# Out projection in plain float32 and a reordered tail, in a hybrid streaming encoder step

## The diff under test

- Out multiplies in plain float32, one `matmul` a block from `raw` and `omix`: the splits of Out's weights and of the mixed tile go, and GpSimd splits no weights any more. The weight slots of the FFN are counted on from Out's (`raw_slot`), and its units 0 to 3 are loaded once the last group's inverse is done.
- The tail's order: convolution and SSM group first, attention group last. In the attention loop `state_output(1)` and `y_out(1)` come one step earlier or more, GELU one step earlier; the gates and the first group's row come ahead of the last attention product.
- The sampled frames of the attention group's four tiles are picked by one product and one reduction (`pick_heads`) instead of four pairs.
- Each group's row has a bank of its own (`row_b = bank[3:7]`), and Out has three accumulators (`OUT_BANKS`), with the first half of three units ahead of their second halves.

```diff
 def raw_slot(n):
-    return n % RAW if n < DEEP_FROM else (n - DEEP_FROM) % DEEP_RAW
+    return n % RAW if n < DEEP_FROM else (n - DEEP_FROM + RAW) % DEEP_RAW
...
-GROUP_SUMS = ("sum_a2", "sum_b", "sum_silu", "sum_c")
+GROUP_SUMS = ("sum_a2", "sum_silu", "sum_c", "sum_b")
...
-    out_b, norm_b, own_b, head_b, row_b = bank[3:5], bank[5], bank[5], bank[7], bank[5:7]
+    out_b, norm_b, own_b, head_b, row_b = (bank[7], bank[3], bank[4]), bank[5], bank[5], bank[7], bank[3:7]
...
-    MIXED = (2, 3, 4, 5, 0, 1, 6, 7)
+    MIXED = (0, 1, 6, 7, 2, 3, 4, 5)
...
@@ SyncE
-        for n in range(NZ + RAW, DEEP_FROM + RAW):
+        sp.wait_ge(s_stored, 16 * (STORES - 1 - KD))
+        sp.wait_ge(s_ginv, len(GROUP_SUMS))
+        for n in (U_GU, U_GU + 1, U_OUT + 4, U_GU + 2, U_OUT + 5, U_GU + 3, U_OUT + 6, U_OUT + 7):
             load(n)
-
-        sp.wait_ge(s_stored, 16 * (STORES - 1 - KD))
-        sp.wait_ge(s_mlo, KD)
-        for n in range(DEEP_FROM + RAW, UNITS):
+        for n in range(U_GU + RAW, UNITS):
             load(n)
...
@@ GpSimd
-        for n in range(4):
-            lo(n)
-        lo(12)
...
-        for n in range(13, UNITS):
-            lo(n)
...
@@ ScalarE
-            hi(u + HI)
...
                 for t in range(2):
                     group_square(hsq[t], omix[:, t, :], D_CONV)
-            if i == STEPS + 1:
                 for t in range(2):
                     gelu(t)
-
-        act.wait_ge(s_picked, 6)
-        for m in range(QT):
-            group_square(qz[m], omix[:, 2 + m, :], NHQ * HD)
-        for g in range(2):
-            group_root(g)
+            if i == STEPS + 1:
+                group_root(0)
+
...
-        act.wait_ge(s_picked, KD)
+        act.wait_ge(s_picked, 4)
         for t in range(2):
             group_square(uT[t], omix[:, 6 + t, :], 2 * P)
-
-        act.wait_ge(s_h_im, 2)
-        act.wait_ge(s_h_re, 2)
-        mixed_hi(*MIXED[:4])
-        for g in range(2, 4):
+        for g in range(1, 3):
             group_root(g)
-        mixed_hi(*MIXED[4:])
+        act.wait_ge(s_picked, 5)
+        for m in range(QT):
+            group_square(qz[m], omix[:, 2 + m, :], NHQ * HD)
+        group_root(3)
...
         for o in range(KD):
-            if o < KD - 1:
-                hi(U_OUT + o + HI)
...
             new_hi(o)
-        for n in range(U_OUT + KD - 1 + HI, U_GU + HIGH_LEAD):
-            hi(n)
+            if o < HIGH_LEAD:
+                hi(U_GU + o)
...
@@ VectorE
+        def pick_heads():
+
+            dve.wait_ge(s_o, STEPS)
+            dve.wait_ge(s_exp, STEPS)
+            v = smp[:, 2:6, 0:MIX_S]
+            win = bass.AP(tensor=v.tensor, offset=v.offset, ap=[list(v.ap[0]), list(v.ap[1]), [1, MIX_S], [SOWN, CORES]])
+            room = minus[0][:, 0, 0:QT * MIX_S * CORES].rearrange("p (m i c) -> p m i c", m=QT, c=CORES)
+            op(room, win, S["mine"].unsqueeze(1).unsqueeze(1).to_broadcast([P, QT, MIX_S, CORES]), ALU.mult)
+            dve.tensor_reduce(omix[:, 2:6, MIX_P:MIX], room, AX.X, ALU.add).then_inc(s_picked, 1)
+            dve.wait_ge(s_picked, 5)
...
-            elif i == 1:
-                lo(13)
...
             elif i == STEPS - 1:
+                s5_last(1)
+                y_out(1)
+            elif i == STEPS:
...
         group_inverse(0)
-        dve.wait_ge(s_o, STEPS)
-        for k in range(2, 6):
-            pick(k)
-        group_inverse(1)
         for t in range(2):
             scaled(t, 0, s_ln, S["ln_g"][:, t:t + 1])
-        for k in range(2, 6):
-            scaled(k, 1, s_mixed, S["heads"][:, k:k + 1])
...
             pick(6 + o)
-        for g in range(2, 4):
+        pick_heads()
+        for g in range(1, 3):
             group_inverse(g)
-        mixed_lo(*MIXED[:4])
         for t in range(2):
-            scaled(t, 2, s_mixed, S["heads"][:, t:t + 1])
+            scaled(t, 1, s_mixed, S["heads"][:, t:t + 1])
         for k in (6, 7):
+            scaled(k, 2, s_mixed, S["heads"][:, k:k + 1])
+        group_inverse(3)
+        for k in range(2, 6):
             scaled(k, 3, s_mixed, S["heads"][:, k:k + 1])
-        mixed_lo(*MIXED[4:])
...
-            lo(U_OUT + o + HI)
+            if 1 <= o < 1 + LEAD:
+                lo(U_GU + o - 1)
...
@@ TensorE
+            if i == STEPS - 2:
+                state_output(1)
             if i == STEPS:
-                state_output(1)
+                group_sum(0, hsq, 2)
             if i == STEPS + 1:
-                group_sum(0, hsq, 2)
-
-        for o in range(2):
-            gates(o)
-        group_sum(1, qz, 6)
-        for g in range(2):
+                for o in range(2):
+                    gates(o)
+                group_row(0)
+
+        group_sum(1, hsq, 4)
+        group_sum(2, uT, 6)
+        for g in range(1, 3):
             group_row(g)
-        group_sum(2, hsq, 8)
-        group_sum(3, uT, 10)
-        for g in range(2, 4):
-            group_row(g)
-
-
-        half = KD // 2
-        for o, i0, i1 in [(0, 0, half), (1, 0, half), (0, half, KD), (1, half, KD)] + [(o, 0, KD) for o in range(2, KD)]:
+        group_sum(3, qz, 10)
+
+        half, ahead = KD // 2, range(OUT_BANKS)
+        for o, i0, i1 in [(o, 0, half) for o in ahead] + [(o, half, KD) for o in ahead] + [(o, 0, KD) for o in range(OUT_BANKS, KD)]:
             n = U_OUT + o
-            pe.wait_ge(*lowered(n))
-            if o >= 2:
-                pe.wait_ge(s_x2, o - 1)
+            if (o, i0) == (1, 0):
+                group_row(3)
+            pe.wait_ge(*unit(n))
+            if o >= OUT_BANKS:
+                pe.wait_ge(s_x2, o - OUT_BANKS + 1)
             for i in range(i0, i1):
                 if o == 0:
-                    pe.wait_ge(s_mlo, i + 1)
+                    pe.wait_ge(s_mixed, i + 1)
                 k = MIXED[i]
-                c = slice(k * P, (k + 1) * P)
-                ins = three_passes(pe, out_b[o % 2][:, 0:MIX], w_hi[hi_slot(n)][:, c], w_lo[raw_slot(n)][:, c], xm_hi[:, k, :], xm_lo[:, k, :], i == 0, i == KD - 1)
+                ins = pe.matmul(out_b[o % OUT_BANKS][:, 0:MIX], raw[raw_slot(n)][:, k * P:(k + 1) * P], omix[:, k, :], start=(i == 0), stop=(i == KD - 1))
```

More of the change, by code:

```diff
@@ L101 @@
 Z = {name: n for n, name in enumerate(Z_UNITS)}
-def low_on_vector(n):
-    return n % 3 == 1 or n >= U_GU + LEAD
 def raw_slot(n):
-    return n % RAW if n < DEEP_FROM else (n - DEEP_FROM) % DEEP_RAW
+    return n % RAW if n < DEEP_FROM else (n - DEEP_FROM + RAW) % DEEP_RAW
 def hi_slot(n):
-    return n % HI if n < DEEP_FROM else (n - DEEP_FROM) % DEEP_HI
+    return (n - DEEP_FROM) % DEEP_HI
 def slot_before(slot_of, n):
     return max((m for m in range(n) if slot_of(m) == slot_of(n)), default=None)
+OUT_BANKS = 3
 def unit_blocks(n):
@@ L198, in slot_order @@
     o += [("y", 0)] + [("bu", 8 + i) for i in range(8)]
-    o += [("conv", 0), ("sum_a", 0), ("y", 1), ("sum_a2", 0), ("glu", 0), ("glu", 1), ("sum_b", 0), ("sum_silu", 0), ("sum_c", 0)]
+    o += [("conv", 0), ("y", 1), ("sum_a", 0), ("sum_a2", 0), ("glu", 0), ("glu", 1), ("sum_silu", 0), ("sum_c", 0), ("sum_b", 0)]
     return o
@@ L336, in encoder_step @@
     xg = [a.sb(f"x2_gain{i}", [P, MIX]) for i in range(2)]
-    a = Arena(nc, e_at, e_r.to)
-    xm_hi, xm_lo = (a.sb(f"xm_{n}", [P, KD, MIX], F32R) for n in ("hi", "lo"))
     ut_at = A.at
@@ L423, in encoder_step @@
     s_raw = [sem(f"w_in{i}") for i in range(DEEP_RAW)]
-    s_hi, s_lo_pool, s_lo_dve, s_used = sem("w_hi"), sem("w_lo_pool"), sem("w_lo_dve"), sem("w_used")
+    s_hi, s_lo, s_used = sem("w_hi"), sem("w_lo"), sem("w_used")
     s_wcg = sem("w_c_gained")
@@ L441, in encoder_step @@
     s_ginv, s_groot, s_grow = sem("group_inverse"), sem("group_root"), sem("group_row")
-    s_picked, s_nsq, s_ln, s_silu, s_mixed, s_mhi, s_mlo = (sem(n) for n in ("picked", "n_sq", "ln", "silu_a", "mixed", "mixed_hi", "mixed_lo"))
+    s_picked, s_nsq, s_ln, s_silu, s_mixed = (sem(n) for n in ("picked", "n_sq", "ln", "silu_a", "mixed"))
     s_x2, s_sq2, s_qadd, s_sum2, s_r2, s_xf, s_xfhi, s_xflo = (sem(n) for n in ("x2", "x2_sq", "x2_sq_added", "x2_sum", "x2_rstd", "xf", "xf_hi", "xf_lo"))
@@ L448, in lowered @@
     def lowered(n):
-        before = sum(low_on_vector(i) for i in range(NZ, n + 1))
-        return (s_lo_dve, before) if low_on_vector(n) else (s_lo_pool, n + 1 - NZ - before)
+        return s_lo, n + 1 - U_GU
     def unit(n):
@@ L572, in _ @@
         chain = Chain(pool, s_pool)
[L574 to L580, removed]
         def op(o, x, y, how):
@@ L664, in hi @@
         def hi(n):
-            if n >= UNITS or n < NZ:
+            if n >= UNITS:
                 return
-            before = slot_before(hi_slot, n)
-            if before is not None and before >= NZ:
-                act.wait_ge(s_used, before + 1)
+            if n == U_GU + HI:
+                act.wait_ge(s_grow, len(GROUP_SUMS))
+            if n >= U_GU + DEEP_HI:
+                act.wait_ge(s_used, n - DEEP_HI + 1)
             act.wait_ge(*unit(n))
```

(28 more changed lines are left out.)

## The computation

```python
def encoder_layer(x, state, p, prompt):
    z = rmsnorm(x, p['norm_mix']) @ p['w_in']
    za, zg, zq, zk, zv, zc = jnp.split(z, SPLITS, axis=-1)
    a = za * jax.nn.sigmoid(zg)
    a, conv_new = causal_dwconv(a, conv_past, p['conv_a_w'], p['conv_a_b'])
    o_a = jax.nn.silu(layernorm(a, p['conv_a_ln_g'], p['conv_a_ln_b']))           # convolution group, 256 wide
    o_b, k_new, v_new = banded_window_attention(q, k, v, past_k, past_v, ...)     # attention group, 512 wide
    o_c, re_new, im_new = s5_mixer(zc, ssm_re, ssm_im, ...)                       # SSM group, 256 wide
    g = p['norm_heads']
    mixed = jnp.concatenate([rmsnorm(o_a, g[:D_CONV]),
                             rmsnorm(o_b, g[D_CONV:D_CONV + D_ATTN]),
                             rmsnorm(o_c, g[D_CONV + D_ATTN:])], axis=-1)
    x = x + mixed @ p['w_out']                                                    # Out: 1024 x 1024
    h = rmsnorm(x, p['norm_ffn'])
    gate, ffn_new = causal_dwconv(h @ p['w_gate'], ffn_past, p['ffn_conv_w'], p['ffn_conv_b'])
    x = x + (jax.nn.silu(gate) * (h @ p['w_up'])) @ p['w_down']                   # FFN, 2816 wide
    return x, (...)

# the ends of two mixers
z = jax.nn.gelu(y); out = z * jax.nn.sigmoid(z @ w_glu + b_glu)                   # SSM group
```

## Baseline

| what | value |
|---|---|
| time, 3 runs | 482.3 to 526.2 us, median 508.69 us |
| the profiled execution: its own time, its span | 483.72 us, 481.8 us (core 1; the cores lie between 475.2 and 481.8 us) |
| busy share of the span | PE 90%, PEld 76%, DVE 71%, ACT 46%, POOL 15% |
| chain that ended last, by engine | PE 61%, DVE 19%, DMA 10%, ACT 4% |
| granted TensorE clock, 225 to 240, 240 to 250, 250 to 260 us | 0.73, 0.50, 0.88 of full |
| the same, 260 to 280, 280 to 290, 290 to 300 us | 1.00, 0.66, 1.00 |
| GpSimd's split of a weight unit (line 580), x7 | 17.8 us busy, 2548 ns each |
| `x_gain` of the FFN's input on VectorE (line 1394), x8 | 8.5 us busy, 1058 ns each |

### Profiler output for the unedited kernel

One profiled execution on the slowest core, in us unless ns is written; L12 is line 12 of the kernel. 1 busy time (PEld: TensorE's weight loads), 2 busy tenths in 40 slices (PEclk: granted clock), 3 DMA queues, 4 the chain that ended last, 5 costly groups with the idle time before them and its releaser, 6 DMA issues.

```text
span 481.8 us, 7157 instructions; the slowest of 8 cores (475.2 to 481.8 us)
## 1 busy us (share of the span) xinstructions
PE 431.5 (90%) x2722; PEld 367.7 (76%) x2722; DVE 339.8 (71%) x620; ACT 222.9 (46%) x433; POOL 70.6 (15%) x91
## 2 busy tenths in 40 slices
PE   0999889999997878649789878999999999999997
PEld 0778778666565545425579868999999999999997
DVE  2973875495799899992446768988888888853530
ACT  3584245322225545245663446656666556634320
POOL 2899800000021112000004320000000000000000
PEclk9999999999899697857659979999999999999999
DMA  8954931222223200000004383555555555565630
GB/s 196 321 133 101 305 137 46 88 88 87 87 88 110 91 2 0 0 1 3 0 1 156 107 306 132 175 175 174 182 184 193 181 181 165 156 197 164 188 124 24
DMA packets 20475, 60.83 MB, mean 126 GB/s; under 512 B 3240, under 2 KB 6088, under 8 KB 20312
## 3 DMA queue, kind: packets, MB, share of 16 engines
q1 hardware_dynamic: 20440, 60.36, 39.5%
HBM read 58.42 MB, written 1.98 MB: 125 GB/s over the span
## 4 chain that ended last, share of the span: by engine, by line
PE 61%; DVE 19%; DMA 10%; ACT 4%; SPq 3%; issue 3%; ACTq 0%; DVEq 0%
PE bank L234 14%; PE bank L235 14%; PE bank L236 14%; PE bank L1456 7%; DMA pre_raw<-in_x_pre 6%; PE bank L1513 3%; DVE s_v L1229 3%; DVE s_t L958 3%; DMA bias_by_distance<-rel 3%; PE bank L1620 2%; DVE sig L997 2%; PE bank L1587 1%; DVE x_gain L1394 1%; PE bank L1579 1%; PE bank L1569 1%
## 5 line engine op out<-in xcount | busy, mean ns | idle before, releaser
L1513 PE MATMUL bank<-w_c,pre_raw 128*128 128x256 f32 x224 | 53.5, 395 | 13.9 <-DVE w_c L972 12.3
L1456 PE MATMUL bank<-x_own,w_raw 128*128 128x320 f32 (+3 forms) x192 | 60.7, 473 | 0.0
L1513 PEld LDWEIGHTS bank<-w_c,pre_raw 128*128 128x128 f32 x224 | 43.4, 198 | 21.3 <-issue 15.6
L234 PE MATMUL bank<-xf_hi,w_hi 128*128 128x264 f32 (+1 forms) x184 | 54.1, 294 | 3.6 <-DVE xf_lo L1379 3.1
L236 PE MATMUL bank<-xf_hi,w_lo 128*128 128x264 f32 (+1 forms) x192 | 55.6, 290 | 0.0
L235 PE MATMUL bank<-xf_lo,w_hi 128*128 128x264 f32 (+1 forms) x184 | 53.5, 291 | 0.0
L1456 PEld LDWEIGHTS bank<-x_own,w_raw 128*128 128x128 f32 x192 | 36.7, 194 | 20.9 <-issue 8.2
L234 PE MATMUL bank<-xf_hi,w_hi_more 128*128 128x262 f32 (+1 forms) x168 | 47.8, 284 | 1.3 <-DVE w_lo L966 1.3
L235 PE MATMUL bank<-xf_lo,w_hi_more 128*128 128x262 f32 (+1 forms) x168 | 47.7, 284 | 0.0
L236 PE MATMUL bank<-xf_hi,w_lo_more 128*128 128x264 f32 (+1 forms) x160 | 45.5, 284 | 0.0
L580 POOL TENSOR_TENSOR w_lo<-w_raw,w_hi 128x1024 fp32r<-128x1024 f32 x7 | 17.8, 2548 | 167.1 <-ACT w_hi L673 167.1
(11 more groups left out here) (283 smaller groups left out, 1091.6 us busy)
## 6 DMA issues: line engine op xcount, KB each, us to landing
w_raw<-in_w_gu SPq DMA_DIRECT2D x24, 512.0 KB, 3.6
w_raw_more<-in_w_gu SPq DMA_DIRECT2D x20, 512.0 KB, 3.6
pre_raw<-in_x_pre SPq DMA_DIRECT2D x14, 512.0 KB, 11.8
w_raw<-in_w_z SPq DMA_DIRECT2D x12, 512.0 KB, 3.9
w_raw<-in_w_o SPq DMA_DIRECT2D x8, 512.0 KB, 3.3
w_raw_more<-in_w_dn SPq DMA_DIRECT2D x8, 512.0 KB, 3.7
w_raw<-in_w_dn SPq DMA_DIRECT2D x8, 512.0 KB, 3.7
x_own<-in_x_own SPq DMA_DIRECT2D x4, 480.0 KB, 12.6
```

The costliest lines, as they stand in the source:

```text
L234: pe.matmul(out, s_hi, m_hi, start=first, stop=False)
L1456: ins = pe.matmul(b[:, 0:n], raw[raw_slot(u)][:, c], x_own[:, k, at:at + n], start=(k == 0), stop=(k == KD - 1))
L1513: pe.matmul(b[:, 0:D_CONV], pre_raw[j % PRE_RAW][:, k, :], wc[:, k, :], start=(k == 0), stop=(k == KD - 1))
```

## Measured

Run time went down by 1.2%.

The changed kernel takes 476.13 us (475.09 us at its fastest) beside 482.87 us of the kernel before; the ratio is 0.988 with a 95% interval of 0.986 to 0.990. That is faster by 1.2%, some 6 us: clear of noise, and short of 2%.

A forecast was written before the change was run, and what follows sets the result against it. It took the small-step chain after attention, Out and the first two FFN units as the path: row sum 4.5 us earlier, plus 1.5 us ahead, about 6 us off 483.72 us; 477 us, 469 to 485 us in 8 of 10 cases.

The forecast's parts named there:

- Ahead of Out: Before the tail: one weight split leaves VectorE in the attention stage and the last softmax waits less, 1.5 us saved.
- The tail: Last attention output to Out's first product: reordered sums, picks, GELU, row and gates take 2 us off, Out starting near 247.5.
- Out in plain float32: Out stage: 29.9 us of products plus 1.5 us for a half-clock start, ending near 279, 1 us later than before.
- The first two FFN units: Behind Out: 16 blocks at 0.37 us, 6 us instead of 12.2 us; row sum at 285 to 286, 4.5 us earlier.
- The clock staying at half through Out: Strongest way to a slower kernel: Out's blocks take twice the time, some 28 us more, about 505 us; slower given 0.06.

## Afterwards

### Why the forecast time was right, and two of its steps were not

The time was forecast at 477 us, 6 us below the kernel before, and came out at 476.13 us, a ratio of 0.988, some 6 us below. That the total is right is luck: two steps missed by more than 3 us each, in opposite ways.

**Main cause.** The kernel became faster because Out in plain float32 needs no split weights. The splits ahead of and in the attention stage were the larger part: with three of them put back there as mere work, and everything else as changed, the kernel took 483.6 us, a ratio of 1.001 to the kernel before, so the whole gain was gone. GpSimd's subtraction ahead of attention held up VectorE's product for the SSM group (S5) beside it (two such products took 4.96 us instead of 2.81 us, 2.15 us more). VectorE's own subtraction in attention step 1 held its chain for 3.3 us: 1.2 us is what it takes alone, and 2.15 us came from GpSimd's next subtraction beside it. Together that is 5.5 us, on instructions of the chain that ended last. Out and the first two FFN units gave another 2.8 us, and the new order of the tail cost some 3 us. The Trainium skill, page "SBUF — State Buffer", section "Who interferes with whom", says that a VectorE instruction with two SBUF inputs contends with a GpSimd instruction that reads SBUF, and that one with a single SBUF input outside the two-port modes does not. The traces agree: the S5 product and VectorE's subtraction, with two inputs in SBUF each, took 2.15 us more, and beside a GpSimd subtraction in Out the residual sum, with one input in a PSUM bank, took its usual 0.42 us. The gain product behind that sum, one SBUF tile times one factor per partition, took 2.08 us there instead of 0.36 us; no run here separates why.

**Ahead of Out: 1.5 us forecast for one split less and an earlier last softmax.** This step failed: the term was too small, and no row stood behind it. The split on VectorE was noted, but not its 3.3 us, and GpSimd's split ahead of attention was left out of the sum. With the tail's old order put back, so that its new order plays no part, the kernel is 4.9 us faster than before up to the last softmax product (1.6 us ahead of attention, 3.3 us in it). With the new order that product comes another 3.9 us earlier, because VectorE takes it ahead of a 4 us wait for TensorE, but the last attention output does not come sooner for it.

**The tail: 2 us off.** This step failed too. From the last attention output to Out's first product 1.6 us were won, near the forecast, but that output comes 7.2 us later behind the last softmax product, so that from attention's start to the output nothing is won: 63.1 us before and after. With the tail's old order put back and Out left in float32 the kernel took 472.89 us, a ratio of 0.979, faster than the whole change, and attention's start to the last output took 59.5 us: the new order costs some 3 us. The forecast named GELU, the row and the gates ahead of the last attention step, and gave no price for them. Putting those back alone won nothing that the times show (ratio 0.991, interval 0.986 to 0.996): at the same granted clock the last output left 3 to 4 us earlier, and Out's first product came 2 us later behind it. Two other changes won about 3 us each; whether they add up was not run. First, the sum of the first group's squares stands ahead of the last turn of the probabilities (their transpose on TensorE), so TensorE waits for ScalarE in the middle of the attention chain; put behind that turn, with GELU and gates back too, the kernel took 473.31 us. Second, the attention group's squares and its sum of 24 products stand alone, behind the other two groups' sums, 5.25 us at half clock; put ahead of them, beside ScalarE's sigmoid and SiLU, the kernel took 473.38 us.

**Out in plain float32: 31.4 us forecast, where the three passes with their waits took 28.3 us.** Right: the products fill 30.8 us, and a block comes every 0.445 us instead of 0.37 us. At that rate 64 blocks take 28.5 us, less than the 29.9 us of the forecast, and the start at half clock, with the last group's row in it, took 2.3 us instead of 1.5 us. The Trainium skill, page "FP8 and Floating Point Precision", section "TensorE Precision Notes", counts four passes for true float32; by that count a block would take an estimated 1.33 times as long as with three passes. The traces show 0.445 to 0.37 us, 1.20 times, so the measurement decides.

**The first two FFN units: 6 us instead of 12.2 us.** Right: 6.0 us. VectorE has kept up with Out's units, TensorE runs on without a gap, and the granted clock is 1.00 there, where it was 0.66 before between 280 and 290 us. Out and these two units together came out 3.7 us shorter than on the core that the forecast was read from, and 2.8 us by the medians over cores, near the 2.5 us that the forecast comes to.

**The clock staying at half through Out, forecast as the way to a slower kernel.** It did not: 0.93 from 242 to 273 us, the first blocks at half.

The last attention step's length differs between the cores of one execution, 15.3 to 19.1 us after the change, and the granted clock goes with it: 0.78 of full in the step on the core with 15.3 us, 0.61 on the one with 19.1 us. In the kernel before the step took 8.1 to 8.7 us at 0.86 to 0.92. So the new order also left TensorE at half clock for more of the step.

What stays open: what makes the clock rise earlier on one core than on another in this step, and how much of the tail's cost is the clock and how much the added work.

### What to carry to other kernels

When a change takes work off a helper engine, look up every place where that work ran, also far ahead of the stage that the change is about, and read beside each which instruction of the pace-setting engine overlapped it and how long the same instruction takes alone. When a tail is reordered, follow each engine's program order as well as the data: a sum put ahead of the last step of a pipeline makes that pipeline wait for the sum's input, and what is ordered last stands alone on the path, at the clock that it finds there (0.50 here, behind idle time). And compare stages at an output that the next stage waits for, and at like granted clocks: a mark inside a stage can come sooner while nothing behind it does.

### What the runs showed of the hardware

A sum of 24 one-column products, each with a full weight load, took 2.81 us behind the gates (granted clock 0.93 in the window from 224 to 228 us of the run with the tail's old order) and 5.25 us in the whole change, at a clock of 0.50 from 229 to 242 us, behind a stretch with TensorE idle for 5.68 us. The 24 weight loads alone span 2.75 and 5.20 us of it, though each product has one column only. Such a sum was thus among the longest pieces of the tail.

VectorE's product of 128x1184 lost nearly all the time that GpSimd's subtraction ran beside it, 2.15 us of 2.3 us of overlap, and so did VectorE's subtraction in attention step 1, 2.15 us of 2.3 us; the first was the cost of a split whose result was used some 110 us later.
